# Sample keys turned in 32x32 blocks by VectorE, scores as sixteen tiles over four banks, four adaLN steps moved

**Profiler page.** How to read it: one execution, slowest core, us unless ns; L and a number is a source line. 1 busy time by engine, 2 the same in 40 slices (tenths; PEclk the granted TensorE clock), 3 DMA queues, 4 the chain that set the end, 5 groups by cost and what they waited for, 6 DMA issues and landing times.

```text
span 916.0 us, 15883 instructions
## 1 busy us (share of the span) xinstructions
PE 873.8 (95%) x6025; PEld 744.8 (81%) x6025; DVE 634.1 (69%) x1222; ACT 380.4 (42%) x767; POOL 322.7 (35%) x319
## 2 busy tenths in 40 slices
PE   3879999999999999999999998999999999999998
PEld 2757778999986666776777798999999999888886
DVE  2437773598746777667585899988888888434434
ACT  1332352221244335767833764444444446323221
POOL 6756200000132441635400328677777773000000
PEclk9979999999999999999999999999999999999999
DMA  7999523264449886393102554333333325422201
GB/s 208 334 376 387 217 55 97 84 210 160 139 159 354 328 330 215 99 302 95 36 1 92 163 142 110 93 93 92 93 94 92 93 92 177 134 92 93 75 0 52
DMA packets 91465, 138.80 MB, mean 152 GB/s; under 512 B 9523, under 2 KB 60243, under 8 KB 89150
## 3 DMA queue, kind: packets, MB, share of 16 engines
q1 hardware_dynamic: 74866, 96.26, 32.6%
q0 software_dynamic: 11680, 40.31, 12.6%
q10 hardware_dynamic: 4844, 1.21, 0.6%
HBM read 130.58 MB, written 11.31 MB: 155 GB/s over the span
## 4 chain that ended last, share of the span: by engine, by line
PE 76%; DVE 8%; POOL 6%; issue 4%; ACT 3%; DMA 2%; DVEq 0%; POOLq 0%; ACTq 0%
PE bank L2441 17%; PE bank L2443 17%; PE bank L2442 17%; PE bank L2435 6%; POOL arena L895 3%; PE bank L2509 3%; PE bank L2788 2%; DMA arena<-in_cache_v_cmp,idq 2%; PE bank L2758 2%; PE bank L2921 2%; PE bank L2451 2%; PE bank L2450 2%; PE bank L2470 2%; PE bank L2953 2%; PE bank L2712 1%
## 5 line engine op out<-in xcount | busy, mean ns | idle before, releaser
L2441 PE MATMUL bank<-s,ring_hi 128*128 128x288 f32 x620 | 184.0, 297 | 4.5 <-DVE ring_lo L539 4.5
L2442 PE MATMUL bank<-s,ring_lo 128*128 128x288 f32 x620 | 182.9, 295 | 0.0
L2443 PE MATMUL bank<-s,ring_hi 128*128 128x288 f32 x620 | 182.3, 294 | 0.0
L2441 PEld LDWEIGHTS bank<-s,ring_hi 128*128 128x128 f32 x620 | 116.2, 187 | 5.5 <-DVE ring_lo L539 5.4
L2443 PEld LDWEIGHTS bank<-s,ring_hi 128*128 128x128 f32 x620 | 116.8, 188 | 0.0
L2442 PEld LDWEIGHTS bank<-s,ring_lo 128*128 128x128 f32 x620 | 116.4, 188 | 0.0
L539 DVE TENSOR_TENSOR ring_lo<-mem,ring_hi 128x512 fp32r<-128x512 f32 x84 | 106.6, 1305 | 2.1 <-POOL mem L982 1.8
L904 POOL DMA_INDIRECT arena<-in_cache_k_slc,idh x16 | 15.4, 963 | 158.6 <-PE bank L2443 151.7
L539 DVE TENSOR_TENSOR dn_w<-wring,dn_w 128x2048 fp32r<-128x2048 f32 (+1 forms) x11 | 23.1, 2097 | 65.8 <-ACT dn_w L536 65.8
L2441 PE MATMUL bank<-dn_w,dn_hi 128*128 128x512 f32 x160 | 62.2, 389 | 0.0
L2442 PE MATMUL bank<-dn_w,dn_lo 128*128 128x512 f32 x160 | 62.2, 389 | 0.0
(11 more groups left out here) (414 smaller groups left out, 2142.8 us busy)
## 6 DMA issues: line engine op xcount, KB each, us to landing
wring<-in_w_gu SPq DMA_DIRECT2D x44, 512.0 KB, 5.2
wring<-in_w_ada SPq DMA_DIRECT2D x16, 1024.0 KB, 13.3
wring<-in_w_in SPq DMA_DIRECT2D x10, 1024.0 KB, 6.6
wring<-in_w_down SPq DMA_DIRECT2D x10, 1024.0 KB, 5.1
wring<-in_w_ada SPq DMA_DIRECT2D x16, 512.0 KB, 8.0
proj<-in_x_prompt SPq DMA_DIRECT2D x4, 512.0 KB, 5.9
mem<-in_state_k_win POOLq DMA_DIRECT2D x8, 256.0 KB, 7.8
mem<-in_state_v_win POOLq DMA_DIRECT2D x8, 256.0 KB, 6.3
```

The lines of the kernel that those rows point to most:

```text
L2441: pe.matmul(dst, sh, ml, start=first and k == 0, stop=False)
L2442: pe.matmul(dst, sl, mh, start=False, stop=False)
L2443: ins = pe.matmul(dst, sh, mh, start=False, stop=last and k == len(pairs) - 1)
```

**Starting point.**

| what | before |
|---|---|
| median time of three runs | 915.66 us (915.48 to 917.11) |
| profiled execution, its own time | 917.9 us |
| span of the profile | 916.0 us |
| busy: TensorE, weight load | 873.8 us (95%), 744.8 us (81%) |
| busy: VectorE, ScalarE, GpSimd | 634.1, 380.4, 322.7 us |
| chain that ended last | TensorE 76%, VectorE 8%, GpSimd 6%, issue 4%, ScalarE 3% |

**Computes.**

```python
mod = jax.nn.silu(c) @ w_ada + b_ada                      # adaLN, six parts of 1024
...
imp = jnp.einsum('bkgqn,nj->bkqj', p_cmp, overlap)        # which blocks are selected
_, idx = lax.top_k(score, n_sel)
...
s = jnp.einsum('bkgqd,bkqmd->bkgqm', qh, k_sel) * scale   # selected keys
p_slc = masked_softmax(s, (pos_sel <= q_pos[:, None])[:, :, None])
o_slc = jnp.einsum('bkgqm,bkqmd->bkgqd', p_slc, v_sel)
s = jnp.einsum('bkgqd,blkd->bkgql', qh, kw) * scale       # window keys
p_win = masked_softmax(s, ...)
o_win = jnp.einsum('bkgql,blkd->bkgqd', p_win, vw)
```

**Patch.** The keys of a sample are no longer turned by TensorE. VectorE turns a gathered page row block by block (32 x 32) from SBUF to SBUF, 128x2048 for each of two samples and 128x1024 for both windows, in one go for a group. A score is then the sum of two products of 32 rows by 32 columns: four row strips give four banks, four column strips are the 2 samples x 2 key heads. So the 2048 keys of a group take 32 products of 512 columns, the window 32 of 128 columns. Queries are put into the four row strips by 16 small products once (`qR`). The values are multiplied in four strips of 32 output rows and 64 columns, where there were two of 64 rows and 128 columns. ScalarE takes over three evacuations of turned probabilities from VectorE. The pages of keys are loaded whole, where they came in halves. The scores of the next group now stand between `turn_probs` and `values` of the current one. Four of the eight steps of the second adaLN product go among the convolution products, their weight chunks too; four stay in groups 1 to 3.

The core of the diff:

```diff
+ADA2_AT = {(0, 1): 0, (0, 3): 1, (1, 1): 2, (1, 3): 3}
+ADA2_LATE = {1: (4,), 2: (5,), 3: (6, 7)}
...
+    def keyed(gp):
+        return [("cS", gp + 1)] * (gp < 3) + [("S", gp, i) for i in range(4)] + [("W", gp, i) for i in range(4)]
+
+    ring += [("yss", 0), ("yss", 1)] + keyed(0)
...
     for gp in range(4):
         more = gp < 3
-        ring += [("S", gp, 0)] + turned(gp, 2) + [("S", gp, 1)]
...
+        ring.append(("Sn", gp))
         if more:
-            ring.append(("imp", gp + 1))
+            ring += [("cPT", gp + 1), ("imp", gp + 1)]
...
         ring += [("PT", gp, i) for i in range(6)]
...
         if more:
-            ring += turned(gp + 1, 0) + turned(gp + 1, 1)
+            ring += [("kct", 2)] * (gp == 0) + keyed(gp + 1)
...
# VectorE
+            def turn_keys(gp):
+                if gp:
+                    want_filled(dve, ("S", gp - 1, 3))
...
+                for b, dst in enumerate((att[:, 0:2048], hbuf[:, 0:2048])):
+                    cache(dve, 16 + 4 * gp + b)
+                    dve.transpose(dst, cring[:, slot_of(16 + 4 * gp + b), :]).then_inc(keys_turned, 1)
...
+                dve.transpose(late[:, 3200:4224], winb[:, 0:1024]).then_inc(keys_turned, 1)
...
             for gp in range(4):
                 more = gp < 3
                 if gp:
                     want_filled(dve, ("PT", gp - 1, 5))
-                scores(gp, 0)
-                key_part(gp, 2)
...
                 if more:
                     cmp_scores(gp + 1)
+                scores(gp, 0)
+                scores(gp, 1)
                 if more:
                     cmp_probs(gp + 1)
                 scores(gp, 2)
...
                 scores(gp, 3)
                 nm = cst[:, C_NEW + 64 * gp:C_NEW + 64 * gp + 64]
                 link(masked(("Sn", gp), ssb[:, 2048:2112], ps(("Sn", gp))[:, 0:64], nm, 4))
                 dve.tensor_reduce(small[:, 112:113], small[:, 104:109], AX, ALU.min).then_inc(s_min, 1)
...
+                if gp:
+                    sample_heads(gp - 1, 0)
+                    sample_heads(gp - 1, 1)
+                    heads_done(gp - 1)
+                for i in range(4):
+                    window_scores(gp, i)
...
+                if more:
+                    cmp_groups(gp + 1)
...
                 if more:
+                    turn_keys(gp + 1)
                     cmp_importance(gp + 1)
                     cmp_rank(gp + 1)
...
                     cmp_select(gp + 1)
# TensorE
+                    if (n, m) in ADA2_AT:
+                        ada_step(2, ADA2_AT[n, m])
...
+            def score(gp, name, kk, n):
+                for i in range(4):
+                    want_free(pe, (name, gp, i))
+                last = [None] * 4
+                for x in range(2):
                     for i in range(4):
...
+                        r = slice(32 * i, 32 * i + 32)
+                        for j in range(4):
+                            c = slice(32 * (2 * gp + j // 2), 32 * (2 * gp + j // 2) + 32)
+                            last[i] = pe.matmul(ps((name, gp, i))[32 * j:32 * j + 32, 0:n], qR[j % 2][x][r, c],
+                                                kk[j // 2][r, j % 2, x], start=x == 0, stop=x == 1)
...
+            def scores(gp):
+                if gp < 3:
+                    cmp_scores(gp + 1)
+                pe.wait_ge(keys_turned, 3 * gp + 2)
+                score(gp, "S", kT, 512)
+                pe.wait_ge(keys_turned, 3 * gp + 3)
+                score(gp, "W", [kTw[:, b] for b in range(2)], 128)
...
                     for s in range(ns):
-                        for b in range(2):
-                            r = slice(64 * b, 64 * b + 64)
-                            pe.matmul(ps(key)[r, 0:128], pp[:, s, r], vv[b][:, s, :], start=s == 0, stop=False)
...
+                        for j in range(4):
+                            r, c = slice(32 * j, 32 * j + 32), slice(64 * (j % 2), 64 * (j % 2) + 64)
+                            pe.matmul(ps(key)[r, 0:64], pp[:, s, r], vv[j // 2][:, s, c], start=s == 0, stop=False)
...
+            scores(0)
             for gp in range(4):
                 more = gp < 3
...
                 score_new(gp)
                 if more:
                     cmp_turn(gp + 1)
+                    cmp_values(gp + 1)
...
+                for kk in ADA2_LATE.get(gp, ()):
+                    ada_step(2, kk)
...
                 turn_probs(gp)
                 if more:
-                    turn_keys(gp + 1, 0)
-                    turn_keys(gp + 1, 1)
+                    if gp == 0:
+                        turn_blocks(2)
+                    scores(gp + 1)
...
                 values(gp)
```

More of the change, by code:

```diff
@@ L175, in plan_banks @@
                 if m == 3:
-                    ring.append(("imp", 0))
+                    ring += [("qR", i) for i in range(4)] + [("imp", 0)]
     ring += [("kct", 1), ("ulast",), ("kTn",)]
     pairs = len(ring)
-    def turned(gp, c):
-        return [("T", gp, c, b) for b in range(2)]
-    ring += turned(0, 0) + [("yss", 0)] + turned(0, 1) + [("yss", 1)]
+    def keyed(gp):
+        return [("cS", gp + 1)] * (gp < 3) + [("S", gp, i) for i in range(4)] + [("W", gp, i) for i in range(4)]
+    ring += [("yss", 0), ("yss", 1)] + keyed(0)
     wide += [("cO", 0)]
@@ L235, in plan_banks @@
                         ([("in", n, t) for n in range(3) for t in range(5)], range(8)),
-                        (ring[:pairs], (0, 1, 2, 3, 4, 5)), (ring[pairs:before], (0, 1, 2, 3, 4)),
+                        (ring[:pairs], (0, 1, 2, 3, 4, 7)), (ring[pairs:before], (0, 1, 2, 3, 4)),
                         (low_ring, (0, 1, 2, 3, 4)), (extra, (5,)),
@@ L249, in plan_weights @@
     c = [(("ada", 0, kk), None) for kk in range(8)]
-    c += [((kind, n, kh), None) for kind in ("in", "cv") for n in range(3) for kh in range(2)]
+    c += [(("in", n, kh), None) for n in range(3) for kh in range(2)]
+    for n in range(3):
+        c += [(("cv", n, kh), None) for kh in range(2)]
+        c += [(("ada", 2, kk), None) for kk in ADA2_AT.values() if kk // 2 == n]
     c += [(("pc", x, 0), None) for x in range(2)]
-    c += [(("ada", g, kk), None) for g in (2, 1) for kk in range(8)]
+    c += [(("ada", 2, kk), None) for kk in range(len(ADA2_AT), 8)]
+    c += [(("ada", 1, kk), None) for kk in range(8)]
     c += [(("wo", n, kh), ("wo", max(n, kh), 4)) for n in range(2) for kh in range(2)]
@@ L330, in decoder_kernel @@
         w1v = att[:, 0:2048].rearrange("p (x j r h) -> p x j r h", x=2, j=8, r=2)
+        kT = [z.rearrange("p (s k e n) -> p k e s n", s=16, k=2, e=2) for z in (att[:, 0:2048], hbuf[:, 0:2048])]
+        kTw = late[:, 3200:4224].rearrange("p (b s k e n) -> p b k e s n", b=2, s=4, k=2, e=2)
+        qR = [list(pieces) for pieces in ((att[:, 2948:3204], att[:, 3204:3460]), (hbuf[:, 4352:4608], late[:, 4224:4480]))]
         gbc = att[:, 5120:7168].rearrange("p (s n) -> p s n", s=2)
@@ L455, in decoder_kernel @@
         cache_loaded = [sem(f"cache_loaded{i}") for i in range(CR)]
-        cache_rest_loaded = [sem(f"cache_rest_loaded{i}") for i in range(CR)]
         win_loaded = [sem(f"win_loaded{i}") for i in range(2)]
@@ L773, in _ @@
             bias(0)
-            for i in range(WR, done):
+            upto = chunk_of["cv", 1, 1] + 1
+            for i in range(WR, upto):
                 load(i)
@@ L798, in _ @@
                                pj[NQ * b:NQ * b + NQ, 4, TVW:TVW + 128])
-            for i in range(done, done + 2):
+            for i in range(upto, done + 2):
                 load(i)
@@ L882, in window @@
             def window(gp, x):
-                if gp:
-                    want_filled(pool, (("T", gp - 1, 4, 1), ("O", gp - 1, 1))[x])
+                if gp and x:
+                    want_filled(pool, ("O", gp - 1, 1))
+                elif gp:
+                    pool.wait_ge(keys_turned, 3 * gp)
                 for b in range(2):
@@ L900, in _, with page @@
                     constants_load()
[L902 to L909, removed]
+            def page(i, name, b):
+                pool.indirect_dma_start(cring[:, slot_of(i), :], None,
+                                        a[name].rearrange("l n (c s) k d -> (l n c) (s k d)", s=16),
+                                        bass.IndirectOffsetOnAxis(idx[:, b:b + 1], 0)
+                                        ).then_inc(cache_loaded[slot_of(i)], 16)
+            want_emptied(pool, ("chunks",))
             pool.wait_ge(turned, 14)
@@ L912, in _ @@
             for gp in range(4):
-                for h in range(2):
-                    for b in range(2):
-                        if gp:
-                            want_filled(pool, ("T", gp - 1, 2 * h + 1, b))
-                        page(16 + 4 * gp + b, "cache_k_slc", 2 * gp + b, h)
+                for b in range(2):
+                    if gp:
+                        pool.wait_ge(keys_turned, 3 * (gp - 1) + b + 1)
+                    page(16 + 4 * gp + b, "cache_k_slc", 2 * gp + b)
```

(143 more changed lines are left out.)

71 lines of the change are left out of this document (15 added, 56 removed).

**Predicted.** TensorE was taken to bound the stage before, with a VectorE-TensorE chain through shared banks after; 7 us for three turns plus 4 for adaLN steps, less 3 for the first group, gave 8 us slower: 923.5 us, range 911 to 933.

**After the run.** Slower: a run takes 4.8% more time than it did.

The changed kernel takes 959.11 us (median of ten runs, 956.94 to 966.81) where the kernel before took 916.23 us in the same comparison: slower by a ratio of 1.0477, interval 1.0449 to 1.0504. The forecast of slower was right, its size (923.5 us, at most 933) far too small. The profiled execution took 954.61 us, with a span of 952.8 us.

The account below looks back on a forecast made before the run.

Parts of the forecast that it names:

- three turns of 25 us: Sample groups, one minimum to the next: VectorE 16.5 us, then TensorE, then VectorE 0.4; 25 against 22.5, 7 us more.
- four moved adaLN steps: Steps at 0.99 us each go to a stretch where TensorE is full: 4 us more.
- the first group: First sample group: with fewer products ahead of it on TensorE, it may gain 3 us.
- VectorE's part: Within one turn: small operations, transposes, ranking, compressed scores and probabilities, and three masks, put at 16.5 us.
- The bank coupling: Five-bank ring: last window tile shares third score tile's bank, so window scores wait for three masks, previous values behind them.
- The price of the tiles: TensorE's small products in the sample groups: 63 ns each, as 32 shortest float32 products took 2.03 us.
- All values of a group: TensorE's values in a turn: 88 small products at 63 ns, 5.5 us, where 3.64 and some 1.8 us stood.
- the 32 products of 512 columns: Score tiles on TensorE: 32 tiles priced at 2 us whatever their width.
- the expected gain: TensorE, each group: about 10 us of key turning and score products removed, about 4 us of small tiles added; lost if chain moves.

**Why the prediction had the right direction and the wrong size.**

**The main cause.** The kernel is slower after the change mainly because keys are gathered late. GpSimd's program asks for the key pages of the next group but one behind a wait for the values of the current group. The change puts those values behind the next group's scores, so the request for the third group's keys moves from 302.1 to 319.9 us; 7.4 us of that is the later start of the whole stage, the other 10.4 us are the order. VectorE, which now turns the keys, sits idle for 12.1 and 12.0 us in the second and third turn (a turn is the time from one group's minimum of the scores to the next one's; there are three). With this one order changed, so that keys are asked for ahead of that wait, the kernel took 929.2 us instead of 959.1, and the three turns 67.1 us instead of 93.7.

**The step that failed.** The forecast was 8 us slower, 923.5 us with 933 at most: 7 us for three turns of 25 us in place of 22.5, 4 us for four moved adaLN steps, less 3 us for the first group. It followed one turn over VectorE and TensorE and let the transposes start as soon as VectorE came to them; the arrival of the key pages that they read stood at nothing in the sum, without a reason. The runs showed 24 us of waiting for them. The prediction had looked at which engine frees a bank, and not at which instruction frees a place in the gather queue. In this case a DMA request that stands behind a wait in its issuing engine's program is a link of the chain like any other.

The 25 us themselves did not hold either. The first turn took 24.6 us, which looks like a hit, but the other two without their waits come to 22.8 and 22.2, and with keys asked for early the three took 67.1 us against 66.2 in the kernel before. So the turns that were to cost 7 us cost 0.9. (VectorE's part was put at 16.5 us; its terms as listed add to 16.2, a slip without weight.) With keys early the kernel was still 1.5% slower, in its profile mainly by the first minimum, 6.4 us later than before. That the forecast had the right direction is then partly luck: its largest term was nearly nothing, and the loss came from a wait that it did not have and from a term that it had too small.

**The bank coupling.** The prediction's own mechanism, window scores that wait for VectorE's masks because of the shared banks, is in the trace: TensorE waits 11.0 us in all for it in the sample groups, 4.1 us at the longest. The Trainium skill, page "TensorEngine Tiling (Array Packing)", section "PSUM Bottleneck", warns that after a speedup of TensorE by tiles the reading of PSUM may become the limit; the 11.0 us are in keeping with it. But it was not the main cause: with the values put ahead of the window scores and nothing else moved, the kernel still took 947.8 us, and VectorE still waited for pages. With keys early as well, the turns fell from 67.1 to 61.5 us, but the time only from 929.2 to 927.7 us, with overlapping intervals.

**The price of the tiles.** Predicted: 63 ns for each small product, whatever its width, from 32 products of one column that took 2.03 us. Measured: the 64 strip products of the selected values took 3.24 us in the changed kernel (51 ns each) at a granted clock of 0.58, and 2.10 us (33 ns each) at 0.93 in the run with keys early and values first. All values of a group took 4.2 us rather than 5.5, so for them the price was too high, by 1.3 us a turn. For the 32 products of 512 columns it was too low: they took 2.34 us at full clock in the first group, and 3.68 us at 0.57 in the first turn, where 2 us were assumed.

**The moved adaLN steps.** Predicted: 4 us, the bare products. With the steps and their weight loads put back the first minimum came 9.9 us earlier and the kernel took 949.1 us, 10 us less. The term was mis-sized since it priced the steps by their products and not by their place in the weight ring, a ring of four buffers that the convolution weights share. ScalarE started to round the last set of convolution weights 8.0 us later, since they now come behind adaLN weights. On TensorE, the products are 4.0 us, a wait for adaLN weights 1.7 us, and a wait for VectorE 2.3 us longer (2.96 against 0.63). That leaves some 2 us, and in the changed kernel the granted clock was 0.84 and 0.86 in two stretches of 10 us there, where it was 1.00 with the steps back. This is counted from the two traces; no run separates the parts.

**The first group.** Predicted: 3 us gained, as TensorE turns no keys ahead of it. With the adaLN steps back, the first minimum came at 282.85 us against 285.32 in the kernel before: 2.5 us gained. In the two other profiles with the steps back it was 0.6 and 3.2 us.

**The clock.** In the three turns of the changed kernel the granted clock was 0.62, 0.66 and 0.70, means between its levels of 1.2 and 2.4 GHz, in a stretch where TensorE waited for VectorE again and again; in the kernel before it was 1.00. It is not the main cause: with keys early the turns were back at 67.1 us while the clock was still 0.70 to 0.77. It has a price, though, as the values (3.24 against 2.10 us) show.

**Where the expected gain went.** With keys early, adaLN steps back and values ahead of the window scores, the kernel took 919.7 us, a ratio of 1.0035 (1.0004 to 1.0066) to the kernel before. So even with none of the three in the way, turning the keys on VectorE and scoring in tiles, with the smaller moves that came along, is no gain. Its profile, of an execution of 913.6 us, has the turns at 65.1 us against 66.2. In them TensorE was busy for 47.2 us at a granted clock of about 0.80, where it had been busy for 64.2 us at 1.00 in the kernel before. The freed time of TensorE became waiting between VectorE and TensorE, at a lower clock: VectorE waited 17.2 us in all, once in each group, for the products with the new keys. Which share the clock has of the last 2 to 3 us is open.

**What to carry to other kernels.**

When a step moves from one engine to another, follow its input back to the request that fetches it, and read that request's place in the issuing engine's program: what does it wait behind, and does the change make that later? A step moved to another stage takes its weights along, so price its place in the weight queue with it. And where an engine was full and in order, work taken from it gave no time here, because its freed time turned into waiting for the engine that took the work over. A turn that comes out near the forecast proves little, as the 24.6 us of the first turn against the forecast 25 show: compare the other turns too.

**What the runs showed of the hardware.**

Products in four strips of 32 output rows came faster than forecast. In the run with keys early and values first, 128 matmul instructions of 64 columns in four column strips took 2.10 us at a granted clock of 0.93, 16 ns for each instruction and 33 ns for each float32 product (two instructions). The same work as 64 instructions of 128 columns in two strips took 3.64 us in the kernel before, at 1.00. The Trainium skill, page "TensorEngine Tiling (Array Packing)", section "Instruction Overhead", gives each matmul some 60 cycles of overhead, an estimate of 25 ns at 2.4 GHz. The trace has less for each recorded instruction and more for each product, but its 16 ns are a mean pace over four strips, so it does not settle what one strip costs.

The products of 32 rows by 32 columns over 512 columns, 32 of them in four row and four column strips, took 2.34 us at full clock and 3.68 us at a granted clock of 0.57.

VectorE's block transpose took 2.31 us for 128x2048 float32 from SBUF to SBUF in the sample groups, the same as in the kernel before at another place (2.30 us), and 1.20 us for 128x1024.
